# Two per-head chains joined on 48 partitions, and the second block's normalization sums moved, in a two-block transformer kernel

### What does this kernel compute?

```python
h = rms_norm(x, norm_w[layer])
proj = jnp.einsum('bsd,de->bse', h, w_in[layer])
(a_xbc, a_z, a_dt, b_q, ..., c_f, c_z, gates) = jnp.split(proj, split_at, axis=-1)

# state-space branch, chunks of 128 tokens
dt = jax.nn.softplus(dt_raw + dt_bias)
a = -jnp.exp(a_log)
a_cum = jnp.cumsum(a_dt, axis=-1)          # a_dt = dt * a, within one chunk

# forgetting attention
log_f = jax.nn.log_sigmoid((f_logit + f_bias).astype(jnp.float32))
cum = jnp.cumsum(log_f, axis=1)            # over all 512 tokens
sc = sc + cum[:, :, start:end, None] - cum[:, :, None, :end]
```

### Which lines change?

The step rates and the forget gates go through one chain on partitions 0 to 47, with a column of biases and a column of signs (1 and -1), instead of two halves on 16 partitions. The absolute value is taken by ACT, which runs absolute value, exp and log at the second tile of its conversions instead of exp and log at the fifth and sixth. DVE makes both running sums by one scan over 512 columns: a row of factors, `keep` (0 at the start of each chunk for the step rates, 1 elsewhere), multiplies the carried value; it is loaded by a second DMA beside the layer's parameters. The row scaling by the rate or by 8 is one operation with a column of factors. DVE's first part stands at the first tile instead of the second, the sums between the tiles (at the fifth) instead of behind them. PE takes the late column sums after tiles 4 and 5 of the first wave instead of after tiles 5 and 7, and the spread at the end of the first raw wave instead of after the second tile of the second.

```diff
-                          {(0, 4): late_sums(2), (0, 6): late_sums(3), (1, 1): lambda: norm_spread(L + 2 * DEPTH)})
+                          {(0, 3): late_sums(2), (0, 4): late_sums(3), (0, 7): lambda: norm_spread(L + 2 * DEPTH)})
...
+                act.dma_start(keep, const[0:48, C_KEEP:C_KEEP + S]).then_inc(s_par, 16)
...
-                def head_exp():
-                    act.wait_ge(s_par, 16 * (L + DEPTH + 1))
+                def head_log():
+                    act.wait_ge(s_par, 32 * (L + 1) + 16 * DEPTH)
                     own(act.activation(lamc[0:16, 0:1], par[0:16, R_ALOG:R_ALOG + 1], ACT.Exp))
-                    act.wait_ge(s("head_abs"), L + 1)
-                    own(act.activation(ya[0:16, :, :], ya[0:16, :, :], ACT.Exp, scale=-1.0))
-
-                def head_log():
-                    own.done()
-                    own(act.activation(ya[0:16, :, :], ya[0:16, :, :], ACT.Ln, bias=1.0))
+                    act.wait_ge(s("head_logits"), L + 1)
+                    own(act.activation(log_part, rates, ACT.Abs))
+                    own.done()
+                    own(act.activation(log_part, log_part, ACT.Exp, scale=-1.0))
+                    own.done()
+                    own(act.activation(log_part, log_part, ACT.Ln, bias=1.0))
...
-                norm(L + 2 * DEPTH, base + 2, {4: head_exp, 5: head_log})
+                norm(L + 2 * DEPTH, base + 2, {1: head_log})
...
                 def first_heads():
                     dve.wait_ge(wave_done, base + 1)
-                    own(dve.tensor_tensor(eb[:, 0, :], psum[0:16, 0, :], spread[0:16, :], ALU.mult))
-                    own(dve.tensor_tensor(eb[:, 1, :], psum[32:48, 0, :], spread[32:48, :], ALU.mult))
+                    own(dve.tensor_tensor(rates, psum[0:48, 0, :], spread[0:48, :], ALU.mult))
+                    dve.wait_ge(s_par, 32 * (L + 1) + 16 * DEPTH)
+                    own.done()
+                    own(dve.tensor_scalar(rates, rates, par[0:48, R_HB:R_HB + 1], par[0:48, R_SIGN:R_SIGN + 1], ALU.add, ALU.mult))
+                    own.done()
+                    dve.nop().then_inc(s("head_logits"), 1)
                     own(dve.tensor_tensor(kv_first[:, :], bank(1), spread, ALU.mult))
...
-                def head_abs():
-                    dve.wait_ge(s_par, 16 * (L + DEPTH + 1))
-                    for a, c in enumerate((R_DTB, R_FB)):
-                        own(dve.tensor_scalar(eb[:, a, :], eb[:, a, :], par[0:16, c:c + 1], None, ALU.add))
-                    own.done()
-                    own(dve.scalar_tensor_tensor(yr, eb, -1.0, eb, ALU.mult, ALU.max))
-                    own.done()
-                    dve.nop().then_inc(s("head_abs"), 1)
-
-                raw_norm(L + 2 * DEPTH, {1: first_heads, 3: head_abs})
+                def head_sums():
+                    dve.wait_ge(s("head_log"), L + 1)
+                    own(dve.tensor_scalar(lamc[0:16, 1:2], lamc[0:16, 0:1], -1.0, None, ALU.mult))
+                    own(dve.scalar_tensor_tensor(log_part, rates, 0.0, log_part, ALU.max, ALU.add))
+                    own.done()
+                    own(dve.tensor_scalar(rates, log_part, lamc[0:48, 1:2], None, ALU.mult))
+                    own.done()
+                    own(dve.tensor_tensor_scan(cbs[0:48, :], keep, rates, 0.0, ALU.mult, ALU.add))
+                    own.done()
+                    dve.nop().then_inc(s("head_rows"), 1)
+
+                raw_norm(L + 2 * DEPTH, {0: first_heads, 4: head_sums})
...
-                dve.wait_ge(s("head_log"), L + 1)
-                own(dve.scalar_tensor_tensor(yr[:, 0, :], eb[:, 0, :], 0.0, yr[:, 0, :], ALU.max, ALU.add))
-                own(dve.scalar_tensor_tensor(yr[:, 1, :], eb[:, 1, :], 0.0, yr[:, 1, :], ALU.min, ALU.subtract))
-                own.done()
-                own(dve.tensor_scalar(eb[:, 0, :], yr[:, 0, :], lamc[0:16, 0:1], -1.0, ALU.mult, ALU.mult))
-                own(dve.tensor_tensor_scan(eb[:, 1, :], yr[:, 1, :], ones[0:16, 0:1].to_broadcast([16, S]), 0.0, ALU.add, ALU.min))
-                own.done()
-                for c in range(QB):
-                    t = slice(c * P, (c + 1) * P)
-                    own(dve.tensor_tensor_scan(cbs[0:16, t], ones[0:16, :], eb[:, 0, t], 0.0, ALU.mult, ALU.add))
-                own(dve.tensor_scalar(yr[:, 1, :], eb[:, 1, :], -8.0, None, ALU.mult))
-                own.done()
-                dve.nop().then_inc(s("head_rows"), 1)
```

More of the change, by code:

```diff
@@ L52 @@
 P_N1, P_N2, P_PS, P_QG, P_KG, P_SUB, P_LAM, P_LINIT, P_LREST, NP1 = 0, 8, 16, 24, 25, 26, 28, 32, 33, 34
-R_N, R_CW, R_CB, R_GB, R_DTB, R_ALOG, R_FB, R_DSK, R_SN, R_SINK, R_FN, NP2 = (
+R_N, R_CW, R_CB, R_GB, R_HB, R_ALOG, R_SIGN, R_DSK, R_SN, R_SINK, R_FN, NP2 = (
     0, 8, 72, 88, 112, 113, 114, 115, 123, 131, 147, 155)
@@ L58 @@
 C_MT, C_WM1, C_WM2 = 464, 592, 1104
-C_C1, C_S1, C_C2, C_S2, NC_ = 1872, 2384, 2896, 3408, 3920
+C_C1, C_S1, C_C2, C_S2, C_KEEP, NC_ = 1872, 2384, 2896, 3408, 3920, 4432
 WM_SWA = 512
@@ L256, in program @@
         spread = sg[:, 7, :]
+        keep = hst[:, :, :].rearrange("p a n -> p (a n)")[0:48, 0:S]
+        rates, log_part = ea[0:48, 0, :], ya[0:48, 0, :]
         cv = merged[:, 0:4, :]
@@ L1156, in _ @@
             act.wait_ge(s("x_out"), DEPTH + 1)
-            act.dma_start(rot[:, :, :], const[:, C_C2:NC_].rearrange("p (a n) -> p a n", a=2)).then_inc(s("rot2"), 16)
+            act.dma_start(rot[:, :, :], const[:, C_C2:C_KEEP].rearrange("p (a n) -> p a n", a=2)).then_inc(s("rot2"), 16)
             act.dma_start(wide_mask[:, :], const[:, C_WM2:C_C1]).then_inc(s("rot2"), 16)
@@ L1751, in _ @@
                 base = L * N2 + DEPTH * N1
-                eb = ea[0:16, :, :]
-                yr = ya[0:16, :, :]
                 def first_heads():
                     dve.wait_ge(wave_done, base + 1)
-                    own(dve.tensor_tensor(eb[:, 0, :], psum[0:16, 0, :], spread[0:16, :], ALU.mult))
-                    own(dve.tensor_tensor(eb[:, 1, :], psum[32:48, 0, :], spread[32:48, :], ALU.mult))
+                    own(dve.tensor_tensor(rates, psum[0:48, 0, :], spread[0:48, :], ALU.mult))
[4 more added lines that the diff above has]
+                    dve.nop().then_inc(s("head_logits"), 1)
                     own(dve.tensor_tensor(kv_first[:, :], bank(1), spread, ALU.mult))
+                    own(dve.memset(lamc[0:48, 1:2], 8.0))
                     own.done()
                     dve.nop().then_inc(drained[0], 2)
-                def head_abs():
-                    dve.wait_ge(s_par, 16 * (L + DEPTH + 1))
-                    for a, c in enumerate((R_DTB, R_FB)):
-                        own(dve.tensor_scalar(eb[:, a, :], eb[:, a, :], par[0:16, c:c + 1], None, ALU.add))
+                def head_sums():
+                    dve.wait_ge(s("head_log"), L + 1)
+                    own(dve.tensor_scalar(lamc[0:16, 1:2], lamc[0:16, 0:1], -1.0, None, ALU.mult))
+                    own(dve.scalar_tensor_tensor(log_part, rates, 0.0, log_part, ALU.max, ALU.add))
                     own.done()
-                    own(dve.scalar_tensor_tensor(yr, eb, -1.0, eb, ALU.mult, ALU.max))
+                    own(dve.tensor_scalar(rates, log_part, lamc[0:48, 1:2], None, ALU.mult))
                     own.done()
-                    dve.nop().then_inc(s("head_abs"), 1)
-                raw_norm(L + 2 * DEPTH, {1: first_heads, 3: head_abs})
+                    own(dve.tensor_tensor_scan(cbs[0:48, :], keep, rates, 0.0, ALU.mult, ALU.add))
+                    own.done()
+                    dve.nop().then_inc(s("head_rows"), 1)
+                raw_norm(L + 2 * DEPTH, {0: first_heads, 4: head_sums})
                 dve.wait_ge(wave_done, base + 2)
@@ L1776, in _ @@
                 own.begin()
-                own(dve.tensor_scalar(par[:, R_CW:R_DTB], par[:, R_CW:R_DTB], 0.5, None, ALU.mult))
+                own(dve.tensor_scalar(par[:, R_CW:R_HB], par[:, R_CW:R_HB], 0.5, None, ALU.mult))
                 own(dve.memset(cbuf[:, :, 0:3], 0.0))
@@ L1782, in _ @@
                 own(dve.tensor_scalar(cum[:, :, :], rot[:, :, :], 0.0, None, ALU.mult))
-                dve.wait_ge(s("head_log"), L + 1)
-                own(dve.scalar_tensor_tensor(yr[:, 0, :], eb[:, 0, :], 0.0, yr[:, 0, :], ALU.max, ALU.add))
-                own(dve.scalar_tensor_tensor(yr[:, 1, :], eb[:, 1, :], 0.0, yr[:, 1, :], ALU.min, ALU.subtract))
+                hi, lo = (cum[0:16, 0, :], cum[32:48, 1, :]), (cum[32:48, 0, :], cum[0:16, 1, :])
                 own.done()
-                own(dve.tensor_scalar(eb[:, 0, :], yr[:, 0, :], lamc[0:16, 0:1], -1.0, ALU.mult, ALU.mult))
-                own(dve.tensor_tensor_scan(eb[:, 1, :], yr[:, 1, :], ones[0:16, 0:1].to_broadcast([16, S]), 0.0, ALU.add, ALU.min))
+                for a, row in enumerate((cbs[0:16, :], cbs[32:48, :])):
+                    own(dve.tensor_scalar(hi[a], row, 1.0, 1.0, ALU.mult, ALU.mult))
                 own.done()
-                for c in range(QB):
```

(22 more changed lines are left out.)

### What does the profiler show before the change?

One profiled execution on the slowest core, in us unless ns is written; L12 is line 12 of the kernel. 1 busy time (PEld: TensorE's weight loads), 2 busy tenths in 40 slices (PEclk: granted clock), 3 DMA queues, 4 the chain that ended last, 5 costly groups with the idle time before them and its releaser, 6 DMA issues.

```text
span 3571.8 us, 49388 instructions
## 1 busy us (share of the span) xinstructions
PE 3431.6 (96%) x17222; PEld 2750.1 (77%) x17222; DVE 1580.0 (44%) x2896; ACT 851.0 (24%) x1717; POOL 2121.4 (59%) x2084
## 2 busy tenths in 40 slices
PE   8999999999999999998999999999989999999998
PEld 6778788878787788886877777777868777777776
DVE  6545441116545531027654552332476545523324
ACT  2123211001232211012213531332122135313321
POOL 7645577767554577765546646445745466464455
PEclk9999999999999999999999999999999999999999
DMA  3211122222111122221212222111212122121121
GB/s 131 95 59 70 59 94 96 104 95 83 71 71 70 66 99 94 94 105 59 83 59 83 72 71 83 71 60 71 96 59 83 59 83 72 71 89 66 60 71 71
DMA packets 39904, 281.25 MB, mean 79 GB/s; under 512 B 4800, under 2 KB 5312, under 8 KB 6336
## 3 DMA queue, kind: packets, MB, share of 16 engines
q1 hardware_dynamic: 38880, 277.96, 21.5%
q10 hardware_dynamic: 864, 1.11, 0.1%
HBM read 276.96 MB, written 2.10 MB: 78 GB/s over the span
## 4 chain that ended last, share of the span: by engine, by line
PE 83%; DVE 8%; issue 3%; ACT 3%; POOL 1%; DVEq 0%; DMA 0%; ACTq 0%; POOLq 0%
PE banks L363 20%; PE banks L365 19%; PE banks L364 19%; PE banks L619 2%; PE banks L620 2%; PE banks L621 2%; PE banks L930 1%; PE banks L954 1%; PE banks L941 1%; PE banks L406 1%; PE banks L590 1%; PE banks L408 1%; PE banks L407 1%; PE banks L933 1%; PE banks L743 1%
## 5 line engine op out<-in xcount | busy, mean ns | idle before, releaser
L326 POOL TENSOR_SCALAR whi<-raw 128x512 fp32r<-128x512 f32 x1040 | 728.5, 709 | 1415.0 <-PE banks L365 1186.8
L331 POOL TENSOR_TENSOR wlo<-raw,whi 128x512 fp32r<-128x512 f32 x1040 | 1437.0, 1392 | 0.0
L363 PE MATMUL banks<-xhi,whi 128*128 128x512 f32 x2832 | 1165.9, 412 | 44.3 <-POOL wlo L331 19.9
L365 PE MATMUL banks<-xhi,wlo 128*128 128x512 f32 x2832 | 1113.6, 393 | 0.0
L364 PE MATMUL banks<-xlo,whi 128*128 128x512 f32 x2832 | 1111.0, 392 | 0.0
L363 PEld LDWEIGHTS banks<-xhi,whi 128*128 128x128 f32 x2832 | 537.3, 190 | 175.5 <-issue 45.1
L365 PEld LDWEIGHTS banks<-xhi,wlo 128*128 128x128 f32 x2832 | 535.3, 189 | 118.2
L364 PEld LDWEIGHTS banks<-xlo,whi 128*128 128x128 f32 x2832 | 537.4, 190 | 105.8 <-issue 8.2
L363 PE MATMUL banks<-yhi,whi 128*128 128x512 f32 x544 | 218.6, 402 | 17.1 <-DVE ylo L1660 5.6
L365 PE MATMUL banks<-yhi,wlo 128*128 128x512 f32 x544 | 215.0, 395 | 0.0
L364 PE MATMUL banks<-ylo,whi 128*128 128x512 f32 x544 | 214.9, 395 | 0.0
(11 more groups left out here) (286 smaller groups left out, 4617.3 us busy)
## 6 DMA issues: line engine op xcount, KB each, us to landing
raw<-weights SPq DMA_DIRECT2D x260, 1024.0 KB, 4.8
x<-x_in SPq DMA_DIRECT2D x4, 512.0 KB, 7.8
out<-merged SPq DMA_DIRECT2D x1, 2048.0 KB, 6.3
rot<-const SPq DMA_DIRECT2D x1, 512.0 KB, 11.6
rot<-const ACTq DMA_DIRECT2D x1, 512.0 KB, 3.8
wide_mask<-const ACTq DMA_DIRECT2D x1, 384.0 KB, 4.4
wide_mask<-const SPq DMA_DIRECT2D x1, 256.0 KB, 12.0
cst<-const SPq DMA_DIRECT2D x1, 232.0 KB, 9.1
```

Of the source, the lines that this page charges most:

```text
L326: pool.tensor_scalar(whi[p][:, w], raw[p][:, w], 1.0, 1.0, ALU.mult, ALU.mult).then_inc(s("hi_written"), 1)
L331: return pool.tensor_tensor(wlo[p][:, w], raw[p][:, w], whi[p][:, w].bitcast(F32), ALU.subtract)
L363: pe.matmul(dst, whi[p][:, w], hi[:, k, :], start=start and i == 0, stop=False)
L365: mm = pe.matmul(dst, wlo[p][:, w], hi[:, k, :], start=False, stop=stop and last_k)
```

### What were the times without the change?

| what | value |
|---|---|
| median of 3 runs | 3569.55 us (3569.35 to 3570.66) |
| profiled execution, own time | 3573.59 us |
| its span | 3571.8 us |
| granted TensorE clock, mean | 0.989 |
| PE busy | 3431.6 us (96%) |
| PEld busy | 2750.1 us (77%) |
| POOL busy | 2121.4 us (59%) |
| DVE busy | 1580.0 us (44%) |
| ACT busy | 851.0 us (24%) |
| chain that ended last | PE 83%, DVE 8%, issue 3%, ACT 3%, POOL 1% |

### What happened to the run time?

Run time stayed within half a per cent, down by 0.25%.

The kernel got faster, by about half of what was forecast. The changed kernel takes 3563.48 us (median of 11 runs, 3557.72 to 3566.31), the kernel before 3570.07 us beside it (11 runs, 3567.62 to 3577.41). The ratio is 0.9975 with a 95% interval of 0.9967 to 0.9983: 0.0025 x 3570 = 8.9 us, between 6 and 12 us, where 3554 us and a gain of 16 us were forecast.

The account below looks back on a forecast made before the run. VectorE's work at the head of each second-block layer was taken as the bound: 6.1 + 2.8 - 2 + 1 = 8 us a layer, 16 us in all, giving 3554 us, between 3548 and 3561.

Parts of the forecast that it names:

- That VectorE's chain sets the stage: Head of each second-block layer: VectorE, almost without gap from first scaled to first gated tile, sets PE's first convolved tile.
- PE's 6.7 us wait: Head of each second-block layer: PE waits for the head rows ahead of the transposes; this wait was to go.
- the two places where PE would still wait: Chunk sums and convolved tile in each second-block layer: PE should still show waits of about 4 us.
- The spread earlier by 2.8 us a layer: The spread comes two tiles of six matmuls earlier, 12 x 0.23 = 2.8 us, with the late sums ready.
- Two microseconds lost to the log chain: Third tile: the log chain holds ScalarE's conversions, estimated to stop VectorE by some 2 us.
- The other side that the forecast feared: Late parameters, squares or conversions starving the third wave: each layer loses 3 to 5 us net, about 3578 us; slower: 0.02.
- One microsecond of small waits falling away: Each second-block layer: about 1 us of small waits falls away.
- VectorE's work shorter by 6.1 us net, its way by 5.1: Per layer: 9.2 us removed against about 3.1 added, net 6.1; way 6.1 - 2 + 1 = 5.1 us.
- removed operations: VectorE per layer: bias additions 1.59, absolute value 2.19, scans 1.20 and 1.36, small row operations some 2.9; 9.2 us.
- added operations: VectorE per layer: bias and sign operation about 0.8, one maximum, one scaling, one scan 1.20 on 48 partitions; about 3.1 us.
- idle time of VectorE: VectorE per layer: some 2 us stopped by ScalarE's conversions, against about 1 us of small waits falling away.

Follow-up runs that it names:

- The other two kernels with the old places: The changed kernel with late sums and spread put back, 3566.63 us, ratio 0.9985; the kernel before with fourth- and fifth-wave splits cut, 3566.57 us, ratio 0.9985.

### Why was the prediction wrong in size and right in kind?

"The way" is here the time on VectorE from the first scaled tile of a layer to its first convolved tile. The splits are POOL's work of dividing a weight wave into high and low parts.

**That VectorE's chain sets the stage: right.** The forecast did not count PE's 6.7 us wait as gained, but only what comes off VectorE's way. With only the column sums and the spread moved, PE waited longer for the head rows, 8.4 for 6.7 us, and the kernel was 6.4 us faster. With the turned columns copied early, PE's 5.6 us wait for the chunk sums vanished and the time stayed the same (ratio to before 0.9978; 0.9975 for the change). PE's waits are where the loss shows, not what makes it. The forecast named the two places where PE would still wait, the chunk sums and the first convolved tile, with about 4 us; they show 5.6 and 1.1 us.

**The spread earlier by 2.8 us a layer: right.** From the last residual addition to the first scaled tile the second layer went from 17.14 to 14.52 us, 2.6 us less. The first layer's figure, 19.00 to 14.83 us, is not used: between profiles of kernels with the same places for the sums it ranged from 13.20 to 16.24 us, the second layer's only from 14.36 to 14.61. The other two kernels with the old places have 17.59 and 17.47 us in the second layer.

**Two microseconds lost to the log chain: 1.2 measured.** So long did VectorE wait for ScalarE's conversion of the third tile. The chain has one table load, of 1.28 us, as the one before had. The other side that the forecast feared, that the chain starves PE in the third wave, did not come: PE waited 2.2 us in all for converted tiles there, 2.4 before.

**One microsecond of small waits falling away: not seen.** No row stood behind this term. VectorE's idle time on the way went from 4.0 to 5.1 us, and 1.2 of that is the wait for ScalarE. The two misses cancel: the forecast had 2 less 1 us for the waits, and 1.1 was measured.

**VectorE's work shorter by 6.1 us net, its way by 5.1: this is the step that failed.** The way went from 40.0 to 38.2 us, 1.9 us shorter. By rows, mean of the two layers:

| term of the way, us | forecast | measured |
|---|---|---|
| removed operations | -9.2 | -9.2 |
| added operations | +3.1 | +4.7 |
| operations that the diff leaves alone | 0 | +1.4 |
| idle time of VectorE | +1 | +1.1 |
| the way | -5.1 | -1.9 |

The measured terms add up to 2.0, as some rows overlap by hundredths. Together with the earlier norm the two layers gained 2 x (2.6 + 1.9) = 9.0 us. The timed gain is 8.9 us with an interval from 6 to 12, so that the two agree to 0.1 us is luck. The sum took each duration as if an operation had only one. It depends on whether POOL is splitting beside it:

- The added operations were priced alone and run beside POOL. One maximum, one scaling and one scan on 48 partitions take 1.03, 1.40 and 1.51 us in the changed kernel, and 0.67, 0.48 and 1.22 us with POOL held back until they are done. That a row's time goes by its length and not by its partitions was right: 0.67 us for 512 columns on 16 partitions and on 48.
- Operations that the diff leaves alone were put at no change. The picked copy went from 0.29 to 1.34 us, the differences of the converted tiles from 8.0 to 8.5 us together. Before, PE stood still inside the third wave and POOL was idle for 15.2 us while VectorE did its row work; in the changed kernel POOL is idle for 4.4 us there and splits the fifth wave beside that work. A later product, on which this split fell before, got shorter by 0.4 and 0.9 us.
- The removed operations were priced beside POOL. The two bias additions and the absolute value took 1.59 and 2.19 us in the kernel before, and 0.86 and 1.21 us where they fell between two splits. But in that kernel, with only the sums and the spread moved, the differences of the converted tiles took 9.6 us instead of 8.0 and the way stayed at 39.8 us. So 1.7 of the 3.8 us came with these operations and did not go with them: the next ones bear it.

**The main cause, outright.** POOL's splits stretch most of what VectorE does beside them (not the six taps), and this stretch stays when operations are taken away; it falls on the added and the remaining ones. It was measured by cutting the two nearest splits down to a few columns in both kernels. VectorE's operations on the way became shorter by 4.4 and 4.8 us in the two layers of the kernel before, and by 4.8 us in both of the changed kernel. The way itself fell from 40.0 to 37.2 us and from 38.2 to 33.5 us; it fell less before because VectorE there then waits 1.8 us for a tile behind ScalarE's logarithm, which the stretch had hidden. So the change shortens the way by 3.7 us without these splits and by 1.9 us with them. Of the 1.4 us that are then still missing from the forecast's 5.1, the price of the removed operations is the largest part: alone they take 7.5 and not 9.2 us. What the timed runs would give without the collision is known roughly: 16.4 us, some 7 us either way, against 13.4 by the way and the norm and 12.9 by the length of the layers in two single profiles, which with the splits differ by 11.6.

The rule behind it was there to be read. The Trainium skill, page "SBUF — State Buffer", section "Who interferes with whom", says that VectorE and GpSimd share a port pair as an exclusive lock: VectorE contends for it in its 2-port modes, where whoever issues first holds it for the whole instruction while the other fully blocks, and with two inputs in SBUF against a GpSimd instruction that reads SBUF. The traces agree in the main: the picked copy ended at 2611.99 us, 0.15 us behind the POOL subtraction (2610.42 to 2611.84) in which it had started, and the scaling ended at 2597.72 us, 0.29 us behind the one from 2595.71 to 2597.43. Both are less than the 0.28 and 0.48 us that the two take alone, so the block does not show as a full one to the tenth of a microsecond; spans on POOL are rough. In which mode the two ran, no run shows. The same section of the Trainium skill says that a VectorE instruction with at most one SBUF input and outside these modes does not contend. Here the six accumulating taps, whose third operand lies in PSUM, took 4.04 to 4.05 us together in every layer and kernel, with POOL at work or with its split cut away.

### What carries over to other kernels?

Price an operation by the rows of the same form with and without the neighbour that it will have after the change. In this kernel a removed operation was worth its time alone, and an added one cost its time beside GpSimd. The stretch does not belong to the operation that shows it: when that one goes, the next one bears it. Before taking a stall away, ask who stood still during it: a stalled PE gave POOL nothing to split and VectorE a clear road, and ending the stall ended that too. Holding the neighbour back, until the head rows were made and the columns picked, gave back 1.6 of 4.7 us of the way, because the held splits fell on other operations.

### What did the runs show that was not expected?

The first block, whose code is the same, took 4.3 us longer in the changed kernel's profile than in the one before (VectorE's last residual addition ahead of the second block starts at 1594.98 and 1590.67 us). Part of it lies here; the columns are the stretch, its length, busy time of PE, PEld, DVE, ACT and POOL, granted TensorE clock, DMA share and GB/s. Before:

```profile
1180.00:1190.00 10.00, 7.18 (x30) 5.23 (x30) 4.14 (x5) 1.06 (x1) 0.09 (x1) 1.00 0.27 105
1190.00:1200.00 10.00, 10.00 (x46) 8.29 (x45) 5.01 (x4) 2.29 (x3) 8.63 (x8) 1.00 0.06 8
```

Changed:

```profile
1180.00:1190.00 10.00, 7.16 (x25) 5.24 (x24) 3.85 (x4) 1.06 (x1) 0.60 (x1) 0.84 0.32 105
1190.00:1200.00 10.00, 10.00 (x37) 8.02 (x36) 3.80 (x4) 2.29 (x3) 6.08 (x7) 0.79 0.01 2
```

The work is the same, and behind the same short idle time of PE the granted clock stayed at 1.00 in one execution and went to 0.84 and 0.79 in the other; PE made 46 matmuls in the second stretch in one and 37 in the other. What makes the difference is not shown. The lowest and the highest time of one kernel are 6 to 12 us apart where six or more runs were made; that such stretches make up this spread fits, but only these two profiles were compared. For a change of 9 us the difference of two single profiles (7.3 us here) is therefore a poor measure. The length of VectorE's way is a better one: it agrees within 0.1 us between the two layers in six of the eight kernels profiled, and within 0.5 in all.

POOL is slowed by the collision too: one subtraction on 128x512 took 1.29 us with VectorE out of its way and 1.72 and 2.16 us beside the head sums.
